# Conditioning rows of two mixers: from TensorE in the mixers to GpSimd in the feed-forwards, with VectorE's loads on SyncE's queue

## The chip, the cores and the metric

The kernel runs on one core of one Trainium2 chip. The metric is device time in microseconds (us) of one execution. Engines: PE (TensorE), VectorE (DVE in the rows), ScalarE (ACT), GpSimd (POOL), and SyncE (SP), which only issues transfers. A 0.3% change is about what a measurement of this kernel can tell from none.

## What is computed

One step of a two-layer trunk over 384 tokens (128 context, 256 latent), width 1024, float32. Each layer is half a SwiGLU feed-forward, a mixer, and half a feed-forward. Layer 0's mixer is neighbourhood attention beside a Fourier mix, layer 1's a gated linear recurrence. Each of the six sub-layers is modulated:

```python
m = jax.nn.silu(cond) @ w + b          # ada_params: two conditions, w is 1024 x 9216 for each layer
shift, scale, gate = m[3*j], m[3*j+1], m[3*j+2]
h = rms_norm(x, g) * (1 + scale) + shift
x = x + 0.5 * gate * ((silu(a) * b) @ w2)   # with a, b = split(h @ w1); in a mixer: x + gate * mixer(h)
```

So ahead of each sub-layer three vectors of 1024 numbers are needed for each of the two conditions, and for these 9216 x 1024 weights of each layer are read. These are the conditioning rows.

## The kernel before

The program is written out by hand for each engine, in order, with semaphores. Stages follow each other: feed-forward (stage 0), attention mixer (1), feed-forward (2), feed-forward (3), recurrence mixer (4), feed-forward (5). Activations are kept transposed, 128 features on the partitions and 384 tokens along them.

**Weights.** All products are made in three parts (high by high, high by low, low by high). A weight chunk of 1 MB (w1 tiles) or 0.7 MB (w2 tiles) is loaded by SyncE into one of two buffers `w_raw`; ScalarE copies its high part to `w_hi` (`split_hi`, L579), VectorE subtracts to get `w_lo` (`split_lo`, L852), and PE multiplies. SyncE loads chunk n when VectorE has split chunk n-2 (L415). A feed-forward has 22 w1 tiles, then 8 w2 tiles of two chunks each. In w1 tile c VectorE first splits chunk c+2, then makes the gated product `g_raw` (L1022), then its part of the conditioning rows, then the low part of the hidden activations (L1033). PE is about one tile ahead of VectorE.

**Conditioning rows.** The 9216 columns of each layer are cut in pairs of 128-column blocks: 72 pairs in the two layers, a pair 1 MB of weights, loaded in two halves into `ada[0]`, `ada[1]`. Eight pairs are made at the start on PE. The others are made ahead of their use, in two ways. In feed-forwards VectorE makes a pair for two w1 tiles (or two w2 tiles): `ada_half` (L860 to L877) multiplies the 256 columns of each of four row blocks by the condition and adds them to `acc`, 8 instructions per half; PE turns `acc` (`ada_turn`, L1298), and VectorE sums and stores (`ada_sum`, L879). In mixers PE makes a pair as a product (`ada_rows`, L1307), VectorE copies it, PE turns it (`ada_step`, L1318). The table `n_pairs` (L324) is 15, 11, 15, 15, 4, 4 pairs by stage.

**Who loads the pairs.** GpSimd issues all loads of pairs (`load_pair`, L501) on its own queue. In a feed-forward each half waits until VectorE has used the same half of the pair before:

```python
pool.wait_ge(s_mac, 8 * (p - 1 - PAIRS_FIRST - rows_before[s]) + 4 * half + 4)
pool.dma_start(ada[half][:, :, :], ...).then_inc(s_adaw[half], 16)
```

Otherwise GpSimd does four selects on the attention bias (stage 1) and the block products and key sums of the recurrence (stage 4).

**Between stages** (`norm`): ScalarE squares, VectorE adds squares, PE means, then VectorE scales `xf` (L973), ScalarE makes `xh`, and VectorE the low part `xl` (L981); PE starts as these come.

Of the kernel before, what the change touches and what calls it, by code (L numbers as in the profile page):

```python
# [21 lines left out]
ALU = mybir.AluOpType  # L22
ACT = mybir.ActivationFunctionType
AX = mybir.AxisListType.X

P = 128
# [99 lines left out]
def build(nc, x_prompt, x_sample, cache_k, cache_v, state_hgrn, c, c_ctx, ada_w, ada_b, norm_g,  # L126
# [5 lines left out]
    with ExitStack() as ctx:  # L132
# [17 lines left out]
        asum = sb("asum", [P, 4])  # L150
        cst = sb("cst", [P, C_KEEP])
        vrow = sb("vrow", [P, 2, P])
# [47 lines left out]
        masks = at("masks", [P, LEVELS * P])  # L200
        assert arena[0] <= SBUF_END - QUADS * 512 * 4
        arena[0] = SBUF_END - QUADS * 512 * 4
        assert arena[0] >= nc.sbuf_base
        first_rows = at("first_rows", [2, QUADS * 512])

# [37 lines left out]
        s_rows = sem("ada_rows_summed")  # L243
        s_rowc = sem("ada_rows_copied")
        s_rowT = sem("ada_rows_turned")
# [57 lines left out]
        s_pl = sem("pool_step")  # L303
# [20 lines left out]
        n_pairs = [15, 11, 15, 15, 4, 4]  # L324
        pair_at = [PAIRS_FIRST + sum(n_pairs[:s]) for s in range(n_stages)]
        n_all = PAIRS_FIRST + sum(n_pairs)
        assert 2 * n_all == DEPTH * NMOD * KT

        norm_pairs = [PAIRS_FIRST + 12 * s for s in range(n_stages)]


        pending = [s > 0 and STAGES[s - 1][0] == "ffn" for s in range(n_stages)]
        rows_before = [sum(n_pairs[r] for r in range(s) if STAGES[r][0] != "ffn") for s in range(n_stages + 1)]
        for s in range(1, n_stages):
            assert norm_pairs[s] <= pair_at[s] - pending[s]
# [54 lines left out]
        def _(sp):  # L390
# [65 lines left out]

            for s, (kind, layer, j) in enumerate(STAGES):
                n0 = BASE[s]
                if kind == "ffn":
                    w1, w2 = ffn_w1[layer, j // 2], ffn_w2[layer, j // 2]  # L460
                    first = 0
                    if s == 0:
                        for slot in range(2):
                            load_w1(slot, slot, w1, slot * P)
                        first = 1
                    with sp.Fori(first, FT // 2) as i:
                        for slot in range(2):
                            load_w1(n0 + 2 * i + slot, slot, w1, (2 * i + slot) * P)
                    with sp.Fori(0, KT) as i:
                        for half in range(2):  # L470
                            load_w2(n0 + FT + 2 * i + half, half, w2, half, i * P)
# [26 lines left out]
        def _(pool):  # L498
            per_layer = NMOD * KT // 2

            def load_pair(p, layer, s):  # L501


                src = ada_w[layer].rearrange("(k p) n -> p k n", p=P)
                col = (p - layer * per_layer) * 256
                for half in range(2):
                    if s is None:
                        pass
                    elif STAGES[s][0] == "ffn":
                        pool.wait_ge(s_mac, 8 * (p - 1 - PAIRS_FIRST - rows_before[s]) + 4 * half + 4)  # L510
                    elif half == 0:
                        pool.wait_ge(s_rows, p - pair_at[s] + rows_before[s])
                    pool.dma_start(ada[half][:, :, :],  # L513
                                   src[:, half * 4:half * 4 + 4, bass.ds(col, 256)]).then_inc(s_adaw[half], 16)

            def load_pairs(s):

                first, end = pair_at[s] + 1, min(pair_at[s] + n_pairs[s] + 1, n_all)
                for a, b in ((first, min(end, per_layer)), (max(first, per_layer), end)):
                    if a < b:  # L520
                        with pool.Fori(a, b) as p:
                            load_pair(p, a // per_layer, s)

            load_pair(PAIRS_FIRST, 0, None)
            load_pairs(0)
# [15 lines left out]
            for i in range(n_pairs[1]):  # L541
                load_pair(pair_at[1] + i + 1, 0, 1)
                if i == 3:
                    pool.wait_ge(s_rpb, 16 * 2 * HEADS)
                if i in (3, 4, 5, 6):
                    window(i - 3)
            steps = [0]

            def link(ins):

                steps[0] += 1
                ins.then_inc(s_pl, 1)
                pool.wait_ge(s_pl, steps[0])

            def block_products(pair):
                b = pair % 2
                for d in range(2):
                    pool.wait_ge(s_dec, 2 * pair + d + 1)
                    for lv in range(LEVELS):
                        t = block_total(pair, d, lv).rearrange("p (n two) -> p n two", two=2)  # L560
                        link(nc.gpsimd.tensor_tensor(block_total(pair, d, lv + 1), t[:, :, 0], t[:, :, 1], ALU.mult))
# [4 lines left out]
            for s in range(2, n_stages):  # L566
                load_pairs(s)
# [273 lines left out]
        def _(dve):  # L841
# [13 lines left out]
            def add_bias(p, n, sums):  # L855
                nc.vector.tensor_tensor(prm[:, bass.ds(2 * p, 2 * n), :], sums,
                                        vt[:, bass.ds(V_ADAB + 2 * p, 2 * n)].unsqueeze(2).broadcast_to([P, 2 * n, 2]),
                                        ALU.add).then_inc(s_ada, n)

            def ada_half(p, half, s, first=False):  # L860

                at = p - PAIRS_FIRST - rows_before[s]
                if half == 0 and not first:
                    dve.wait_ge(s_adaT, at)
                dve.wait_ge(s_adaw[half], 16 * (p - PAIRS_FIRST) + 16)
# [13 lines left out]
            def ada_sum(p, s):  # L879

                at = p - PAIRS_FIRST - rows_before[s]
# [6 lines left out]
            def copy_rows(s, i):  # L888

                at = rows_before[s] + i  # L890
                dve.wait_ge(s_rows, at + 1)
                if at:
                    dve.wait_ge(s_rowT, at)
# [872 lines left out]
```

## Time and profile before

| | us |
|---|---|
| median of 3 runs | 1894.24 (1889.66 to 1894.31) |
| the profiled execution | 1890.31, its span 1888.6 |
| busy: PE, VectorE, ScalarE, GpSimd | 1765.3, 1162.5, 664.9, 135.8 |
| stages 0 to 5, about | 272, 212, 270, 270, 311, 274, with the ends and norms between them 30 to 53 each |

The span is the stretch from the first to the last instruction of the profiled execution. Busy times overlap, and neighbouring instructions of an engine are pipelined: a row can last some 0.1 us longer than the distance to the next start. Where an order in time is read, the distance between starts is what counts. In the rows, "<-" points from the operands to the result, and "[idle ... <-X]" gives the idle time ahead and what ended it.

### The profile page before, as it was taken

The page shows a single profiled execution, that of the slowest core. Times are in us where ns is not written, and L with a number is a line of the kernel's source. Part 1 is how long each engine was busy: PE and PEld are TensorE (multiplying, and loading weights), DVE is VectorE, ACT ScalarE, POOL GpSimd, SP SyncE. Part 2 cuts the span into 40 slices and gives each one's busy share as a digit, 9 for nine tenths or more (in the row PEclk, how much of TensorE's full clock was granted, in tenths as well). Part 3 has the DMA queues.
Part 4 walks back from the last instruction along what each step waited for, and adds up shares of the span by engine and source line. Part 5 has one row for each costly group of instructions (what it writes and reads, how often), then busy time and mean ns, then how long its engine had stood idle before and what let it go on. Part 6 is the DMA issues. An engine that isn't in the chain of part 4 may idle for free.

```text
span 1888.6 us, 26791 instructions
## 1 busy us (share of the span) xinstructions
PE 1765.3 (93%) x9814; PEld 1634.4 (87%) x9814; DVE 1162.5 (62%) x2002; ACT 664.9 (35%) x872; POOL 135.8 (7%) x196
## 2 busy tenths in 40 slices
PE   6799999899999899999799999899898877999997
PEld 2799999677657899999799999868898877999996
DVE  2687876722322778876878886646657557853334
ACT  2334322412221543422443432243453434434322
POOL 0000000022000000000000000012110100000000
PEclk9899999999658999999899999999999988999999
DMA  9266655475102366655466655643222203644341
GB/s 323 83 181 184 184 162 166 142 232 164 39 1 68 107 184 187 186 160 166 122 184 188 184 161 167 183 140 103 81 86 75 93 28 90 189 124 132 109 127 64
DMA packets 349009, 262.05 MB, mean 139 GB/s; under 512 B 15257, under 2 KB 326802, under 8 KB 348946
## 3 DMA queue, kind: packets, MB, share of 16 engines
q1 hardware_dynamic: 325746, 191.45, 34.8%
q0 software_dynamic: 18432, 67.12, 11.2%
q10 hardware_dynamic: 4768, 2.62, 0.5%
q8 instruction: 42, 0.69, 0.2%
q14 instruction: 21, 0.17, 0.0%
HBM read 258.01 MB, written 3.15 MB: 138 GB/s over the span
## 4 chain that ended last, share of the span: by engine, by line
PE 86%; DVE 7%; issue 2%; SPq 2%; DMA 2%; ACT 1%; POOL 0%; ACTq 0%; DVEq 0%
PE bank L1285 24%; PE bank L1287 23%; PE bank L1286 23%; PE bank L1625 3%; PE bank L1314 2%; DVE xf L973 2%; PE bank L1583 1%; DMA ada<-in_ada_w 1%; PE bank L1303 1%; PE bank L1366 1%; DVE xl L981 1%; DVE rr L964 1%; PE bank L1561 1%; PE bank L1558 1%; PE bank L1384 1%
## 5 line engine op out<-in xcount | busy, mean ns | idle before, releaser
L852 DVE TENSOR_TENSOR w_lo<-w_raw,w_hi 128x2048 fp32r<-128x2048 f32 (+1 forms) x188 | 389.1, 2070 | 453.9 <-ACT w_hi L579 452.4
L1285 PE MATMUL bank<-xh,w_hi 128*128 128x384 f32 x1664 | 563.9, 339 | 0.3 <-issue 0.3
L1286 PE MATMUL bank<-xl,w_hi 128*128 128x384 f32 x1664 | 557.4, 335 | 0.0
L1287 PE MATMUL bank<-xh,w_lo 128*128 128x384 f32 x1664 | 557.4, 335 | 0.0
L579 ACT ACTIVATE w_hi<-w_raw 128x2048 fp32r<-128x2048 f32 (+1 forms) x188 | 325.6, 1732 | 335.7 <-PE bank L1287 301.5
L1285 PEld LDWEIGHTS bank<-xh,w_hi 128*128 128x128 f32 x1664 | 313.7, 189 | 3.4 <-issue 3.4
L1286 PEld LDWEIGHTS bank<-xl,w_hi 128*128 128x128 f32 x1664 | 313.8, 189 | 0.0
L1287 PEld LDWEIGHTS bank<-xh,w_lo 128*128 128x128 f32 x1664 | 313.3, 188 | 0.0
L875 DVE SCALAR_TENSOR_TENSOR acc<-ada,cond,acc 128x256 f32<-128x256 f32 x686 | 301.9, 482 | 10.5
L1285 PE MATMUL bank<-gg,w_hi 128*128 128x384 f32 x768 | 260.8, 340 | 1.2 <-DVE gg L1129 1.2
L1287 PE MATMUL bank<-gg,w_lo 128*128 128x384 f32 x768 | 259.6, 338 | 0.0
L1286 PE MATMUL bank<-gg,w_hi 128*128 128x384 f32 x768 | 259.3, 338 | 0.0
L513 POOL DMA_DIRECT2D ada<-in_ada_w x128 | 96.0, 751 | 1346.2 <-DVE acc L875 1035.6
L1285 PEld LDWEIGHTS bank<-gg,w_hi 128*128 128x128 f32 x768 | 144.2, 188 | 2.3 <-DVE gg L1129 1.4
L1286 PEld LDWEIGHTS bank<-gg,w_hi 128*128 128x128 f32 x768 | 144.3, 188 | 0.0
L1287 PEld LDWEIGHTS bank<-gg,w_lo 128*128 128x128 f32 x768 | 144.2, 188 | 0.0
L624 ACT ACTIVATE gg<-g_raw 128x384 f32 (+1 forms) x88 | 46.2, 526 | 251.9 <-DVE g_raw L1022 251.9
L621 ACT ACTIVATE silu_a<-bank 128x384 f32<-128x384 f32 x88 | 43.2, 491 | 200.1 <-PE bank L1287 189.9
L1380 PE MATMUL bank<-xh,w_hi 128*128 128x384 f32 x96 | 40.0, 417 | 26.6 <-ACT xh L610 26.6
L1314 PE MATMUL bank<-ada,cond 128*2 128x256 f32 x240 | 54.5, 379 | 4.9 <-DMA ada<-in_ada_w 2.9
L1033 DVE TENSOR_TENSOR gg<-g_raw,gg 128x384 f32 (+1 forms) x88 | 48.8, 554 | 15.2 <-ACT gg L624 15.2
L1625 PE MATMUL bank<-xf 128*128 128x128 f32 x192 | 31.3, 322 | 24.4 <-issue 21.1
(183 smaller groups left out, 1723.7 us busy)
## 6 DMA issues: line engine op xcount, KB each, us to landing
w_raw<-in_ffn_w SPq DMA_DIRECT2D x176, 512.0 KB, 5.0
ada<-in_ada_w POOLq DMA_DIRECT2D x128, 512.0 KB, 4.0
w_raw<-in_mix_w_in SPq DMA_DIRECT2D x56, 512.0 KB, 4.6
w_raw<-in_ffn_w SPq DMA_DIRECT2D x64, 384.0 KB, 3.5
w_raw<-in_ffn_w SPq DMA_DIRECT2D x64, 320.0 KB, 3.9
first_ada<-in_ada_w SPq DMA_DIRECT2D x8, 1024.0 KB, 13.3
w_raw<-in_mix_w_out SPq DMA_DIRECT2D x16, 512.0 KB, 5.6
bias<-in_na_rpb SPq DMA_DIRECT2D x16, 96.0 KB, 6.6
```

Source lines behind the costliest of these rows:

```text
L513: pool.dma_start(ada[half][:, :, :], src[:, half * 4:half * 4 + 4, bass.ds(col, 256)]).then_inc(s_adaw[half], 16)
L579: nc.scalar.activation(w_hi[slot][:, 0:size], w_raw[slot][:, 0:size], ACT.Copy).then_inc(s_hi, 1)
L621: nc.scalar.activation(silu_a[slot][:, :], ps[2 * slot][:, 0:T], ACT.Silu).then_inc(s_sa, 1)
L624: nc.scalar.activation(gg[:, bass.ds(cc, 1), 0, :].rearrange("p a t -> p (a t)"), g_raw[slot][:, :], ACT.Copy).then_inc(s_gh, 1)
L852: nc.vector.tensor_tensor(w_lo[slot][:, 0:size], w_raw[slot][:, 0:size], w_hi[slot][:, 0:size].bitcast(F32), ALU.subtract).then_inc(s_lo, 1)
L875: ins = nc.vector.scalar_tensor_tensor(acc[:, cnd, :], ada[half][:, k, :], scalar, acc[:, cnd, :], ALU.mult, ALU.add)
L1033: nc.vector.tensor_tensor(gg[:, bass.ds(cc, 1), 1, :].rearrange("p a t -> p (a t)"), g_raw[slot][:, :], gg[:, bass.ds(cc, 1), 0, :].rearra ...
L1285: nc.tensor.matmul(out, ah, bh, start=first, stop=False)
L1286: nc.tensor.matmul(out, ah, bl, start=False, stop=False)
L1287: return nc.tensor.matmul(out, al, bh, start=False, stop=last)
L1314: last = nc.tensor.matmul(ps[7][0:2, 0:256], cond[:, k, :], ada[k // 4][:, k % 4, :], start=(k == 0), stop=(k == KT - 1))
L1625: last = nc.tensor.matmul(bank[:, cc * P:(cc + 1) * P], joint[lv % 2][:, h, cc * P:(cc + 1) * P], both_ways(qq, h, cc, lv), start=True, st ...
```

## The change

The mixers make no conditioning rows any more; `ada_rows`, `ada_step` and VectorE's copies are gone. Their 15 pairs, and three of VectorE's (it has 14, 14, 14, 4 instead of 15, 15, 15, 4), are made by GpSimd in feed-forwards: 12 in stage 0, 3 each in stages 2 and 3. GpSimd loads a pair into buffers of its own (`pada`), makes it with eight additions and products, PE turns it (`pool_turn`, in w1 tiles of even number from tile 6 on, then in w2 tiles), VectorE sums it (`pool_sum`). GpSimd starts the first pair of a stage when PE is done with the last stage, and ends a pair only when the pair before is turned. The loads of VectorE's pairs move to SyncE's queue, between the weight chunks. VectorE's last tile of a feed-forward makes no conditioning rows any more.

```diff
-        n_pairs = [15, 11, 15, 15, 4, 4]
+        n_pairs = [14, 0, 14, 14, 0, 4]
+        pool_pairs = [12, 0, 3, 3, 0, 0]
+        POOL_LAG = 3
...
+            def load_half(p, half, s, p_first):
...
+                if not (isinstance(p, int) and p == PAIRS_FIRST):
+                    sp.wait_ge(s_mac, 8 * (p - 1 - PAIRS_FIRST - pool_before[s]) + 4 * half + 4)
+                sp.dma_start(ada[half][:, :, :],
...
+                    def w1_steps(a, b, loads, turn):
+                        for x, y in split_layers(a, b, pair_at[s]) if loads else ((a, b),):
+                            with sp.Fori(x, y) as i:
+                                for slot in range(2):
+                                    load_w1(n0 + 2 * i + slot, slot, w1, (2 * i + slot) * P)
+                                    if loads:
+                                        load_half(pair_at[s] + i, slot, s, x + pair_at[s])
...
+                    for d in range(KT):
+                        for half in range(2):
+                            load_w2(n0 + FT + 2 * d + half, half, w2, half, d * P)
+                        if d % 2 == 1 and n_w1 + d // 2 < n_pairs[s]:
+                            for half in range(2):
+                                load_half(pair_at[s] + n_w1 + d // 2, half, s, pair_at[s] + n_w1 + d // 2)
...
+            def add_products(n, more):
+                if n:
+                    pool.wait_ge(s_pm, n)
                 for half in range(2):
+                    pool.wait_ge(s_pw[half], 16 * (n + 1))
+                    for cnd in range(2):
+                        scalar = cond[:, 4 * half:4 * half + 4, cnd].unsqueeze(2).broadcast_to([P, KT // 2, 256])
+                        if half == 0:
+                            ins = nc.gpsimd.tensor_tensor(pprod[:, cnd, :, :], pada[half][:, :, :], scalar, ALU.mult)
+                            if cnd == 1:
+                                chain(ins)
+                        else:
+                            chain(nc.gpsimd.tensor_tensor(ptmp[:, :, :], pada[half][:, :, :], scalar, ALU.mult))
+                            chain(nc.gpsimd.tensor_tensor(pprod[:, cnd, :, :], pprod[:, cnd, :, :], ptmp[:, :, :], ALU.add))
+                    if more:
+                        load_half(n + 1, half)
+                chain(nc.gpsimd.tensor_tensor(pprod[:, :, 0:2, :], pprod[:, :, 0:2, :], pprod[:, :, 2:4, :], ALU.add))
+                if n:
+                    pool.wait_ge(s_pT, n)
+                nc.gpsimd.tensor_tensor(pacc[:, :, :], pprod[:, :, 0, :], pprod[:, :, 1, :], ALU.add).then_inc(s_pm, 1)
...
+            def stage_pairs(s):
+                if pool_pairs[s]:
+                    if s:
+                        pool.wait_ge(s_used, BASE[s])
...
                     if size:
                         split_lo(n + 2, 0, size)
                     if last:
-                        ada_part()
                         sum_squares(s + 1)
...
+            def pool_turn(n):
+                pe.wait_ge(s_pm, n + 1)
...
             def norm(m):
-                if 0 < m < n_stages and not pending[m]:
-                    pe.wait_ge(s_ada, pair_at[m])
+                if m and pool_before[m]:
+                    pe.wait_ge(s_adp, pool_before[m])
...
-                if m < n_stages and STAGES[m][0] != "ffn":
-
-                    ada_turn(pair_at[m] - 1, m - 1)
-                    ada_rows(m, 0)
...
-                    ada_step(s, pair + i)
```

The order on SyncE's queue in the loop over w1 tiles, before. `w_lo_done` counts VectorE's splits.

```order
L417 ISA [waits w_lo_done]
L417 DMA w_raw0<-in_ffn_w1 128x8x128
L417 ISA
L417 DMA w_raw0<-in_ffn_w1 128x8x128
L417 ISA [waits w_lo_done]
L417 DMA w_raw1<-in_ffn_w1 128x8x128
L417 ISA
L417 DMA w_raw1<-in_ffn_w1 128x8x128
```

The same loop in the change. `ada_products_added` (`s_mac` in the code) counts VectorE's products of a pair.

```order
L432 ISA [waits w_lo_done]
L432 DMA w_raw0<-in_ffn_w1 128x8x128
L432 ISA
L432 DMA w_raw0<-in_ffn_w1 128x8x128
L484 ISA
L485 ISA [waits ada_products_added]
L485 DMA ada0<-in_ada_w 128x4x256
L432 ISA [waits w_lo_done]
L432 DMA w_raw1<-in_ffn_w1 128x8x128
L432 ISA
L432 DMA w_raw1<-in_ffn_w1 128x8x128
```

The load of half a pair, with its wait for VectorE's products, now stands between two weight chunks. The other half stands in the same way behind the second chunk.

The order on GpSimd in stage 0, one pair, in the change; before, its queue held only loads of pairs at this place.

```order
L574 TENSOR_TENSOR pprod_76<-pada0_74,cond 128x1024 [waits pool_ada_loaded0,pool_products_added]
L574 TENSOR_TENSOR pprod_76<-pada0_74,cond 128x1024
L563 DMA pada0_74<-in_ada_w 128x4x256 [waits pool_ada_step]
L578 TENSOR_TENSOR ptmp_77<-pada1_75,cond 128x1024 [waits pool_ada_loaded1]
L579 TENSOR_TENSOR pprod_76<-pprod_76,ptmp_77 128x1024 [waits pool_ada_step]
L578 TENSOR_TENSOR ptmp_77<-pada1_75,cond 128x1024 [waits pool_ada_step]
L579 TENSOR_TENSOR pprod_76<-pprod_76,ptmp_77 128x1024 [waits pool_ada_step]
L563 DMA pada1_75<-in_ada_w 128x4x256 [waits pool_ada_step]
L582 TENSOR_TENSOR pprod_76<-pprod_76 128x2x512
L585 TENSOR_TENSOR pacc_78<-pprod_76 128x512 [waits pool_turned,pool_ada_step]
```

Eight operations of GpSimd came in for each pair, and the loads of the next pair stand between them.

## Rows read from the trace of the kernel before

**Rows 1.** The page's busy times: engine, busy us, share of the span, instructions.
```profile
PE 1765.3 (93%) x9814; PEld 1634.4 (87%) x9814; DVE 1162.5 (62%) x2002; ACT 664.9 (35%) x872; POOL 135.8 (7%) x196
```

**Rows 2.** Stretch, us, busy PE, PEld, DVE, ACT, POOL (instructions), granted clock, DMA share, GB/s.
```profile
71.00:343.00 272.00, 272.00 (x1583) 271.51 (x1582) 203.80 (x356) 93.29 (x91) 20.96 (x28) 1.00 0.60 174
915.00:945.00 30.00, 19.71 (x82) 16.84 (x82) 24.54 (x51) 15.47 (x31) 1.50 (x2) 0.83 0.25 74
```

**Rows 3.** VectorE in order of time, inside w1: start us, us, what.
```profile
204.10 2.29 DVE L852 TENSOR_TENSOR w_lo<-w_raw,w_hi 128x2048 fp32r<-128x2048 f32 x1 [1.19 <-ACT w_hi L579]
206.77 3.62 DVE L875 SCALAR_TENSOR_TENSOR acc<-ada,cond,acc 128x256 f32<-128x256 f32 x8
212.42 2.29 DVE L852 TENSOR_TENSOR w_lo<-w_raw,w_hi 128x2048 fp32r<-128x2048 f32 x1 [1.55 <-ACT w_hi L579]
214.63 0.55 DVE L1022 TENSOR_TENSOR g_raw<-silu_a,bank 128x384 f32<-128x384 f32 x1
215.09 0.68 DVE L883 TENSOR_REDUCE asum<-bank 128x4 f32<-128x512 f32 x1
219.46 0.55 DVE L1033 TENSOR_TENSOR gg<-g_raw,gg 128x384 f32 x1
223.87 3.62 DVE L875 SCALAR_TENSOR_TENSOR acc<-ada,cond,acc 128x256 f32<-128x256 f32 x8
```

**Rows 4.** ScalarE in order of time, the same stretch.
```profile
210.48 1.91 ACT L579 ACTIVATE w_hi<-w_raw 128x2048 fp32r<-128x2048 f32 x1
219.25 1.91 ACT L579 ACTIVATE w_hi<-w_raw 128x2048 fp32r<-128x2048 f32 x1
```

**Rows 5.** SyncE's queue and GpSimd in order of time, the same stretch.
```profile
206.56 1.00 SPq L417 DMA_DIRECT2D w_raw<-in_ffn_w  x2
211.04 0.75 POOL L513 DMA_DIRECT2D ada<-in_ada_w  x1 [7.21 <-DVE acc L875]
```

**Rows 6.** The page's DMA issues: count, size of one, median us to landing.
```profile
w_raw<-in_ffn_w SPq DMA_DIRECT2D x176, 512.0 KB, 5.0
ada<-in_ada_w POOLq DMA_DIRECT2D x128, 512.0 KB, 4.0
```

**Rows 7.** GpSimd's costliest additions and products: count, busy us, mean ns.
```profile
L564 POOL TENSOR_TENSOR ksum<-hk 128x768 f32<-128x768 f32 x4 | 7.3, 1826 | 0.3
L561 POOL TENSOR_TENSOR tots<-hp 128x384 f32<-128x384 f32 x8 | 6.6, 827 | 165.9 <-ACT hk L751 165.7
```

**Rows 8.** GpSimd and VectorE in order of time, at three meetings.
```profile
408.08 2.46 POOL L536 TENSOR_SCALAR_AFFINE_SELECT bias<-bias 64x2304 f32<-64x2304 f32 x1
409.33 3.35 DVE L852 TENSOR_TENSOR w_lo<-w_raw,w_hi 128x2048 fp32r<-128x2048 f32 x1 [15.59 <-ACT w_hi L579]
...
1389.75 3.02 POOL L561 TENSOR_TENSOR tots<-tots 128x192 f32<-128x192 f32 x6
1402.15 2.15 POOL L561 TENSOR_TENSOR tots<-tots 128x192 f32<-128x192 f32 x6
1389.62 1.34 DVE L1173 TENSOR_TENSOR hk<-hk,tots 128x384 f32<-128x384 f32 x2 [0.71 <-ACT xf L767]
1289.34 1.02 DVE L1173 TENSOR_TENSOR hk<-hk,hp 128x384 f32<-128x384 f32 x2
```

**Rows 9.** VectorE at a stage's end, and first and last of a norm.
```profile
346.05 3.62 DVE L875 SCALAR_TENSOR_TENSOR acc<-ada,cond,acc 128x256 f32<-128x256 f32 x8
...
631.99 2.06 DVE L973 SCALAR_TENSOR_TENSOR xf<-x,mod_a,rr 128x128 f32<-128x128 f32 x6
640.55 2.06 DVE L981 SCALAR_TENSOR_TENSOR xl<-xf,prm,xh 128x128 fp32r<-128x128 f32 x6
```

**Rows 10.** PE's row products and their turns, all: busy us, mean ns, idle.
```profile
L1314 PE MATMUL bank<-ada,cond 128*2 128x256 f32 x240 | 54.5, 379 | 4.9 <-DMA ada<-in_ada_w 2.9 <-DVE prm L856 2.0
L1324 PE MATMUL bank<-cst,acc 2*128 2x2 f32 x30 | 4.2, 207 | 0.0
```

More of the change, by code:

```diff
@@ new lines, in add_products @@
+                    if more:
[8 more added lines that the diff above has]
+                        pool.wait_ge(s_used, BASE[s])
+                    first = pool_before[s]
+                    for half in range(2):
+                        load_half(first, half)
+                    for i in range(pool_pairs[s]):
+                        add_products(first + i, i + 1 < pool_pairs[s])
@@ L1014, in ffn, with w1_tile @@
                 n_w1 = min(n_pairs[s], FT // 2)
-                def w1_tile(cc, slot, size, p, last=0):
+                def w1_tile(cc, slot, size, p, last=0, by_pool=None):
                     n = n0 + cc
@@ L1024, in ada_part @@
                     def ada_part():
+                        if by_pool is not None and slot == 1:
+                            pool_sum(by_pool, s)
                         if p is not None:
@@ L1051, in ffn, with step @@
-                for slot in range(2):
-                    w1_tile(FT - 2 + slot, slot, HALF * P, pa + n_w1 - 1 if n_w1 == FT // 2 else None, s)
+                    w1_tile(slot, slot, KT * 256, pa, None)
+                n_pool = min(pool_pairs[s], FT // 2 - POOL_LAG)
+                marks = sorted({1, POOL_LAG, POOL_LAG + n_pool, n_w1, min(n_w1 + 1, FT // 2), FT // 2 - 1, FT // 2})
+                for a, b in zip(marks, marks[1:]):
+                    def step(i, size):
+                        by_pool = pool_before[s] + i - POOL_LAG if POOL_LAG <= a < POOL_LAG + n_pool else None
+                        for slot in range(2):
+                            if a == n_w1 and slot == 0:
+                                ada_sum(pa + n_w1 - 1, s)
+                            w1_tile(2 * i + slot, slot, size, pa + i if a < n_w1 else None, s, by_pool)
+                    if a == FT // 2 - 1:
+                        step(a, HALF * P)
+                    else:
+                        with dve.Fori(a, b) as i:
+                            step(i, KT * 256)
@@ L1072, in w2_tile @@
                     residual(d, ps[4 + e])
[L1073 to L1077 removed]
+                    ada_part()
+                for i in range(KT // 2):
                     for e in range(2):
[L1079 to L1082 removed]
+                        last = i == KT // 2 - 1 and e == 1
+                        w2_tile(2 * i + e, e, chunk_size(BASE[s + 1]) if last else HALF * P, i, last)
             def next_lo(n):
@@ L1425, in out_products, with out_projection @@
                     last.then_inc(s_used, 1)
-            def out_projection(s, n, parts, pair, ahead=0):
+            def out_projection(s, n, parts, ahead=0):
                 for i in range(4):
@@ L1440, in ffn, with w1_tile @@
                 n_w1 = min(n_pairs[s], FT // 2)
-                def w1_tile(cc, slot, first, guard, turn=None):
+                def w1_tile(cc, slot, first, guard, turn=None, by_pool=None):
                     if guard:
@@ L1456, in w1_tile @@
                                 ada_turn(*turn)
+                            if by_pool is not None and k == 2:
+                                pool_turn(by_pool)
                             for e in range(2):
@@ L1481, in w2_tile @@
                                 ada_turn(*turn)
+                            if by_pool is not None and half == 0 and kk == 4:
+                                pool_turn(by_pool)
                             last = mm3(bank[:, 0:T], wtile(half, kk, P, 0, P), hidden(half * HALF + kk),
@@ L1596, in mix0 @@
                 pe.wait_ge(s_at, 4)
[L1597 removed]
+                out_projection(s, n0 + 8, hidden)
             def mix1(s):
```

251 lines of the change are left out of this document (106 added, 145 removed).

## The prediction

> **What bounds the kernel now.** I read the page's busy times of the engines first, then the table by stage, then the order of time of VectorE, ScalarE, SyncE and GpSimd inside one pair of feed-forward tiles. They show GpSimd at 7% and VectorE at 62% [rows 1]; the share is a mean over stages, so the stage table decides. In the first feed-forward PE is busy for all 272 us at a granted clock of 1.00 (2.4 GHz), and VectorE for 204 us of it [rows 2]: PE sets the pace, and VectorE has a quarter of its time free. A step of two w1 tiles lasts 223.87 - 206.77 = 17.1 us [rows 3], 8.55 us a tile. What matters for the change is how early a weight chunk comes: SyncE issues it at 206.56, just after the split of the chunk it overwrites; its second half goes out 0.5 us later and lands about 5 us after that [rows 5, 6], at 212.1. ScalarE reads it at 219.25, in the next split of that slot (the one at 210.48 is the other slot's) [rows 4]. So a chunk lands 7 us early, and that is all the cover there is.
>
> **What is taken away.** PE loses the 15 pairs of row products and their turns: 54.5 us + 4.2 us, and 4.9 us of idle before them [rows 10], 63.6 us. The first product group of each mixer (16 of 240 matmuls, 3.6 us) ran while PE waited for the norm, so 7.2 us come off: 56 us. At three stage ends VectorE does eight products of 3.6 us ahead of the sum of squares [rows 9]; they leave the last tile: 3 x 3.6 = 11 us. Together **-67 us**. That VectorE has three pairs fewer in the feed-forwards is free either way, as PE is the bound there.
>
> **What SyncE's queue now waits for.** The load of a half of VectorE's pair p waits until VectorE has used that half of pair p-1. GpSimd made this wait with nothing behind it. On SyncE it stands between weight chunk m and chunk m+1, and it ends in VectorE's tile m-2. Chunk m+1 is the first thing that VectorE (after ScalarE) needs in tile m-1. So the two-deep prefetch is gone: tile m-1 cannot begin before tile m-2's products end and a load has been issued and landed. The old issue shows the moment: GpSimd's load goes out at 211.04, right behind the product group that ends at 210.39 [rows 3, 5]. In the new order the chunk issued at 206.56 would follow the product group that ends at 219.46, 13 us later, against 7 us of cover: about 6 us late. After that each tile starts the next one, as a loop:
> - wait to issue 0.17 us (206.39 to 206.56), the ada half's issue and the chunk's first, 0.5 us each (two in 1.00 us), then 5.0 us from the second to landing: 6.2 us alone [rows 3, 5, 6]; with 512 KB of ada ahead in the same transfer queue I take 6.7. Bounds: 5.2 (if the ada half costs nothing) and 7.5.
> - ScalarE's split, 210.48 to 212.42: 1.94 us, and 0.1 us to see the landing [rows 3, 4].
> - VectorE's split, 212.42 to 214.63: 2.21; gating product to 215.09: 0.46.
> - products: 215.09 to 219.46, 4.37 us in the even tile (with the sum of the pair before); 3.62 us in the odd one, from 206.77 [rows 3].
>
> Even 15.8, odd 15.0, mean 15.4 us a tile against 8.55: **+6.8 us**. The wait stands before chunks 3 to 22 in three feed-forwards (14 pairs) and before 3 to 8 in the last (4 pairs). The first of these makes PE late by only 2.5 us: a product group that ends at 210.39 gives a split chunk at 210.39 + 6.7 + 0.1 + 1.94 + 2.21 = 221.3, and PE is free for it at about 218.8, 0.4 us before ScalarE's split at 219.25 [rows 4]. So 3 x (2.5 + 19 x 6.8) + (2.5 + 5 x 6.8) = **+432 us**. With the bounds (5.3 and 7.6 us a tile) 330 to 480. In the w2 part the wait ends before the next chunk is due, and costs nothing. PE then works 8.5 of 15.4 us; around a norm, where it also pauses, the granted clock is 0.83 on average [rows 2]. At 1.2 GHz a tile would take 17 us, at most 1.7 us over the loop; I add nothing.
>
> **What GpSimd's arithmetic costs VectorE.** A pair is seven operations of 1024 elements a partition and one of 512. The row nearest to them took 1.826 us for 768 (contiguous, two inputs), another 0.827 us for 384 [rows 7]: in proportion 2.2 and 2.4 us, and by the slope between the two 2.5; I take 2.4, by the row nearest in size: 7 x 2.4 + 1.2 = 18.0 us a pair. Eighteen pairs would be nothing if they ran beside VectorE. They don't: where GpSimd's select (408.08 to 410.54) stood in the way, VectorE's split took 3.35 us and not 2.29; where VectorE multiplied keys, six small GpSimd products took 3.02 us and not 2.15, and the two VectorE ones 1.34 and not 1.02 [rows 8]. Each waits for the other's whole instruction, and they take turns. The Trainium skill says the same (SBUF — State Buffer, Who interferes with whom): a VectorE instruction with two SBUF inputs and a GpSimd instruction that reads SBUF exclude each other for the whole instruction; this rule speaks against the change. By the skill's GPSIMD Engine Reference (section 3.1, 4497 ns for 2048 elements) an operation would be an estimated 2.25 us, and the term below 6% smaller.
>
> No row shows the products on `acc` (two SBUF inputs, two-operation form) against GpSimd: below, they cost nothing; above, all of the 18 x 18.0 = 324 us is added. I take them to wait like the split and the key products, which also read two SBUF inputs, and place them:
> - Norms. 32 scalings and low parts follow each other without a gap, 631.99 to 642.6 [rows 9]. GpSimd starts at the stage's beginning and has pair 0 and all but the last operation of pair 1 to do before PE's first turn. Of these 15, 13 meet the norm in the first stage (30 us) and 14 in each of the two others (32 us), at the head of the chain: +94 us.
> - Steps 3 to 10 of the first stage: one pair per step, released by PE's turn 3 us into a tile. About half its operations meet products (three waits, 6 us), the split (1.6 us) and the odd tile's products and the extra row sum (2 us); the others run while VectorE waits for its chunk: 9.7 x 8 = 78 us.
> - The third pair of the two later stages, 11 us each: 22 us. Two pairs in w2, where VectorE has slack: 10 us.
>
> Together **+204 us**. The mixers' few GpSimd operations stay as they are.
>
> **Sum.** 1890.3 (the profiled execution, 0.2% under the median of 1894.24) - 67 + 432 + 204 = 2459: **2460 us**. Its own range goes half the way to each bound, the loop 381 to 456 and the shared access 102 to 264: 2305 to 2545.
>
> **Rivals.**
> - *The loop holds, but the products do not wait for GpSimd.* For: GpSimd's part is far from the rows that show exclusion. Against: three kinds of VectorE rows show it. 1890 - 67 + 432 = 2255 us. Chance 0.15.
> - *The chunks still come in time, only the shared access costs.* Then VectorE is the bound where GpSimd works: per step 2 splits x 2.21, 14 products x 0.45 and 2 subtractions x 0.5 = 11.7 us [rows 3], and 18.0 us of GpSimd, 29.7 against 17.1: 8 x 12.6 = 101, norms 94, the rest 38: 1890 - 67 + 233 = 2056 us. Against: the wait stands ahead of the chunk in program order. The Trainium skill (DMA: Bandwidth & Descriptors, Issuing engines are not separate DMA queues) would make the move of the loads cost nothing, as all queues share the engines; that is about transfers, and the wait of the issuing engine is another thing. Chance 0.08.
> - *Faster.* The loads' move and GpSimd's work are both hidden: 1890 - 67 = 1823 us. This holds if chunks land before VectorE's split falls due, so if the loop came to under 8.55 us, and GpSimd takes no turns. The removed rows, which are certain, speak for it. Chance 0.07.
> - *Worse*: all of GpSimd's 324 us on the path, and the loop at its upper bound: over 2600 us. Chance 0.04.
>
> **Numbers.** The forecast has 0.66. The range 2200 to 2600 takes in the forecast and the first rival, and leaves out 0.2. Faster by over 0.3% (what a measurement of this kernel can tell from no change): 0.07; within it 0.01; slower 0.92.
>
> **What would show it.** In the w1 tiles of the three large feed-forwards ScalarE's split should wait for the DMA of its chunk, some 7 us a tile, PE busy a little over half, a step at 31 us, and at about 40 us where GpSimd works. In the last feed-forward only the first eight tiles or so stretch. GpSimd's operations should take 2.4 us alone and up to 2 us more where VectorE splits; VectorE's products, 0.45 us now, up to 2.9 us. Norms with GpSimd beside them should take about 40 us and not 10. Mixers should lose 55 us or so. The forecast is wrong if chunks still land before the split falls due, or if products keep 0.45 us beside a working GpSimd.

## The result, and the profile after

The changed kernel takes 2540.68 us (median of 4 runs, 2538.41 to 2543.04), the kernel before 1894.28 us beside it: a ratio of 1.342, with a 95% interval of 1.339 to 1.344. It is slower by 646 us. The forecast was 2460 us, its range 2200 to 2600.

The page's busy times of the kernel after (engine, busy us, share of the span, instructions; the profiled execution took 2543.04 us, its span is 2541.2):

```profile
PE 1884.8 (74%) x9604; PEld 1759.7 (69%) x9604; DVE 1348.6 (53%) x1954; ACT 668.4 (26%) x872; POOL 375.5 (15%) x248
```

No engine is busier than 74%, against 93% for PE before [rows 1]: the kernel waits. Where, the table by stage tells (from one norm to the next: stretch, us, then busy PE, PEld, DVE, ACT, POOL, granted clock, DMA share, GB/s). Shown are the first feed-forward, the attention mixer and the last feed-forward:

```profile
62.00:629.00 567.00, 350.76 (x1694) 334.51 (x1694) 358.22 (x414) 109.70 (x119) 215.03 (x115) 0.78 0.36 106
629.00:868.00 239.00, 220.53 (x990) 175.35 (x990) 85.37 (x180) 68.07 (x136) 16.03 (x7) 0.77 0.26 76
...
2192.00:2541.00 349.00, 302.65 (x1630) 297.10 (x1630) 154.98 (x222) 105.15 (x117) 0.00 (x0) 0.93 0.37 104
```

PE works 351 of 567 us in the first feed-forward, at a granted clock of 0.78; before, behind the norm, it worked all of 272 us at 1.00 [rows 2]. Measured from the first scaling of one norm to that of the next, the six stages last 567, 240, 489, 491, 343 and 349 us; before they lasted 301, 271, 299, 301, 354 and 302. So +266, -31, +190, +190, -11 and +47 us: the mixers win a little, every feed-forward loses. DMA is busy for a third of the time, against 0.60 before [rows 2], so its bandwidth is not what is short.

The list of waits names what PE, ScalarE and VectorE waited for (in total, times, longest):

```profile
DVE w_lo L919 <- ACT w_hi L646: 952.0, 143, 21.7
ACT w_hi L646 <- DMA w_raw<-in_ffn_w: 681.8, 68, 30.5
...
PE bank L1342 <- DVE g_raw L1080: 261.2, 49, 7.8
...
PE bank L1372 <- DVE psum L958: 144.8, 11, 14.6
```

Sixty-eight times ScalarE's split waits for its weight chunk to land: that is the wait foreseen. The last line was not foreseen: PE's turn of a pair of GpSimd's waits for VectorE's row sum of the pair before.

**The loop.** VectorE, ScalarE and SyncE in order of time in the third feed-forward, where GpSimd is idle (start us, us, what):

```profile
1171.24 2.29 DVE L919 TENSOR_TENSOR w_lo<-w_raw,w_hi 128x2048 fp32r<-128x2048 f32 x1 [8.74 <-ACT w_hi L646]
...
1173.91 3.63 DVE L942 SCALAR_TENSOR_TENSOR acc<-ada,cond,acc 128x256 f32<-128x256 f32 x8
1177.46 0.55 DVE L1093 TENSOR_TENSOR gg<-g_raw,gg 128x384 f32 x1
1187.41 2.29 DVE L919 TENSOR_TENSOR w_lo<-w_raw,w_hi 128x2048 fp32r<-128x2048 f32 x1 [9.40 <-ACT w_hi L646]
...
1194.46 0.55 DVE L1093 TENSOR_TENSOR gg<-g_raw,gg 128x384 f32 x1
1203.89 2.29 DVE L919 TENSOR_TENSOR w_lo<-w_raw,w_hi 128x2048 fp32r<-128x2048 f32 x1 [8.88 <-ACT w_hi L646]
...
1185.47 1.91 ACT L646 ACTIVATE w_hi<-w_raw 128x2048 fp32r<-128x2048 f32 x1 [9.01 <-DMA w_raw<-in_ffn_w]
...
1201.95 1.91 ACT L646 ACTIVATE w_hi<-w_raw 128x2048 fp32r<-128x2048 f32 x1 [10.76 <-DMA w_raw<-in_ffn_w]
...
1177.71 0.37 SPq L485 DMA_DIRECT2D ada<-in_ada_w  x1
1178.62 1.00 SPq L432 DMA_DIRECT2D w_raw<-in_ffn_w  x2
1194.73 0.37 SPq L485 DMA_DIRECT2D ada<-in_ada_w  x1
1195.38 1.00 SPq L432 DMA_DIRECT2D w_raw<-in_ffn_w  x2
```

The products end at 1177.46; only then SyncE issues the half pair (1177.71) and behind it the weight chunk (1178.62). ScalarE starts on the chunk at 1185.47, VectorE at 1187.41. Before, the chunk was issued right behind the split and landed 7 us early [rows 3 to 6]. From split to split it is now 16.2 us, in the next tile 16.5, against 8.55.

**The shared access.** The same view where GpSimd works (first feed-forward), and at its norm:

```profile
185.78 3.68 DVE L919 TENSOR_TENSOR w_lo<-w_raw,w_hi 128x2048 fp32r<-128x2048 f32 x1 [9.52 <-ACT w_hi L646]
...
189.85 9.47 DVE L942 SCALAR_TENSOR_TENSOR acc<-ada,cond,acc 128x256 f32<-128x256 f32 x8
...
182.99 1.91 POOL L578 TENSOR_TENSOR ptmp<-pada,cond 128x1024 f32<-128x1024 f32 x1
184.98 2.34 POOL L579 TENSOR_TENSOR pprod<-pprod,ptmp 128x1024 f32<-128x1024 f32 x1
187.40 3.83 POOL L578 TENSOR_TENSOR ptmp<-pada,cond 128x1024 f32<-128x1024 f32 x1
...
61.83 11.82 DVE L1031 SCALAR_TENSOR_TENSOR xf<-x,mod_a,rr 128x128 f32<-128x128 f32 x6
```

Eight products take 9.47 us and not 3.62 [rows 3], the split 3.68 and not 2.29, GpSimd's product beside the split 3.83 where it takes 1.91 alone (182.99, while VectorE waits); six scalings take 11.82 us and not 2.06 [rows 9]. The whole norm runs from 61.83 to 97.7, 36 us against 10.6. By form, all the products and the two costliest operations of GpSimd (count, busy us, mean ns):

```profile
L942 DVE SCALAR_TENSOR_TENSOR acc<-ada,cond,acc 128x256 f32<-128x256 f32 x644 | 375.3, 624 | 9.8
...
L579 POOL TENSOR_TENSOR pprod<-pprod,ptmp 128x1024 f32<-128x1024 f32 x36 | 90.7, 2519 | 2.8
L578 POOL TENSOR_TENSOR ptmp<-pada,cond 128x1024 f32<-128x1024 f32 x36 | 74.9, 2082 | 2.0
```

### The profile page after: what moved, and what is told of

It reads as the page before. It is cut to its first block, busy times and chain, and to the rows that moved or that the text cites. A ratio compares the mean times of both kernels' runs of the same rounds, so it can differ in the third digit from the quotient of the medians.

```text
span 2541.2 us, 25624 instructions
## 1 busy us (share of the span) xinstructions
PE 1884.8 (74%) x9604; PEld 1759.7 (69%) x9604; DVE 1348.6 (53%) x1954; ACT 668.4 (26%) x872; POOL 375.5 (15%) x248
## 4 chain that ended last, share of the span: by engine, by line
PE 38%; DVE 20%; DMA 17%; issue 13%; ACT 7%; SPq 5%; DVEq 1%; ACTq 0%
DMA w_raw<-in_ffn_w 16%; PE bank L1342 10%; PE bank L1343 9%; PE bank L1344 9%; DVE acc L942 7%; ACT w_hi L646 6%; DVE xf L1031 3%; DVE xl L1039 2%; SPq L432 2%; PE bank L1664 2%; DVE g_raw L1080 2%; DVE w_lo L919 1%; SPq L485 1%; PE bank L1622 1%; DVE asum L950 1%
## 5 line engine op out<-in xcount | busy, mean ns | idle before, releaser
L1342 PE MATMUL bank<-xh,w_hi 128*128 128x384 f32 x1664 | 625.0, 376 | 261.2 <-DVE g_raw L1080 261.2
L1343 PE MATMUL bank<-xl,w_hi 128*128 128x384 f32 x1664 | 606.1, 364 | 0.0
L1344 PE MATMUL bank<-xh,w_lo 128*128 128x384 f32 x1664 | 603.8, 363 | 0.0
L1342 PEld LDWEIGHTS bank<-xh,w_hi 128*128 128x128 f32 x1664 | 353.8, 213 | 276.6 <-DVE w_lo L919 276.6
L942 DVE SCALAR_TENSOR_TENSOR acc<-ada,cond,acc 128x256 f32<-128x256 f32 x644 | 375.3, 624 | 9.8
L1343 PEld LDWEIGHTS bank<-xl,w_hi 128*128 128x128 f32 x1664 | 353.4, 212 | 0.0
L1344 PEld LDWEIGHTS bank<-xh,w_lo 128*128 128x128 f32 x1664 | 350.2, 210 | 0.0
L1372 PE MATMUL bank<-cst,pacc 128*128 128x128 f32 x72 | 17.6, 393 | 152.2 <-DVE psum L958 144.8
L1422 PE MATMUL bank<-xh,w_hi 128*128 128x384 f32 x96 | 49.4, 514 | 104.6 <-ACT xh L677 104.6
L563 POOL DMA_DIRECT2D pada<-in_ada_w x36 | 28.4, 790 | 555.7 <-PE bank L1344 494.8
L1422 PEld LDWEIGHTS bank<-xh,w_hi 128*128 128x128 f32 x96 | 26.7, 278 | 119.9 <-ACT xh L677 78.3
L585 POOL TENSOR_TENSOR pacc<-pprod 128x512 f32<-128x512 f32 x18 | 23.7, 1318 | 525.3 <-PE bank L1372 525.1
```

The costliest lines, as they stand in the source:

```text
L942: ins = nc.vector.scalar_tensor_tensor(acc[:, cnd, :], ada[half][:, k, :], scalar, acc[:, cnd, :], ALU.mult, ALU.add)
L1342: nc.tensor.matmul(out, ah, bh, start=first, stop=False)
L1343: nc.tensor.matmul(out, ah, bl, start=False, stop=False)
L1344: return nc.tensor.matmul(out, al, bh, start=False, stop=last)
L1422: nc.tensor.matmul(out, w, xh[:, k, :], start=(k == 0 and w is ws[e][0]), stop=False)
```

## The experiments

The theory: a loop through SyncE's queue (+432 us), and GpSimd's reads of SBUF (the memory that holds the tiles) against VectorE's two-operand instructions (+204). Each is taken out alone, then both.

**1. The loads two chunks later.** VectorE's half pair is issued behind the weight chunk of a tile that comes two tiles later, so that its wait has always ended.

```diff
-                                        load_half(pair_at[s] + i, slot, s, x + pair_at[s])
+                                        load_half(pair_at[s] + i - 1, slot, s, x + pair_at[s] - 1)
```

> The change, with one edit on SyncE's queue: the load of each half pair stands two weight chunks later, so that its wait ends before the next chunk is due. Theory (the wait in SyncE's queue holds the chunks back, a loop of 16.4 us a tile as measured): the loop goes, 3 x (2.5 + 19 x 7.9) + (2.5 + 5 x 7.9) = 500 us less, about 2050 us; tiles without GpSimd beside them are back at 8.3 to 8.8 us, steps with GpSimd at about 30 us instead of 42. Rival (GpSimd's work makes nearly all of the loss, the queue little): 2450 us or more, tiles without GpSimd still near 16 us.

Measured: 2079.14 us (2078.21 to 2080.06), 462 us less. ScalarE's waits for weight chunks in the feed-forwards are gone but for two:

```profile
ACT w_hi L650 <- DMA w_raw<-in_ffn_w: 32.8, 2, 31.3
```

Tiles without GpSimd are back at 8.3 to 8.8 us from split to split. The same loads, on the same queue, with the same wait: only what stands behind the wait has changed. The loop is shown, and taking it out gives back some seven tenths of the loss (462 of 646 us). That is 38 us less than expected; the part on the prediction says why.

**2. GpSimd's arithmetic left out.** One fill stands in place of its eight operations.

```diff
-                            chain(nc.gpsimd.tensor_tensor(ptmp[:, :, :], pada[half][:, :, :], scalar, ALU.mult))
...
-                nc.gpsimd.tensor_tensor(pacc[:, :, :], pprod[:, :, 0, :], pprod[:, :, 1, :], ALU.add).then_inc(s_pm, 1)
+                nc.gpsimd.memset(pacc[:, :, :], 0.0).then_inc(s_pm, 1)
```

> The change, with GpSimd's eight additions and products of a pair left out; a fill of its sum with zeros stands for them, so 18 of the 72 pairs of conditioning rows are not computed. Loads, PE's turns and VectorE's row sums stay. Theory (GpSimd's operations hold VectorE's and VectorE's hold GpSimd's): 204 us by the prediction's terms, so about 2330 us; steps of the first feed-forward fall from 42 to about 33 us, the norms ahead of stages 0, 2 and 3 from 34 or more to 10 us. Rival (the longer steps come from PE, which in its turn waits for the row sum of the pair before): steps stay near 42 us, 2480 us or more, and only the norms get shorter.

Measured: 2377.39 us (2375.74 to 2380.81), 163 us less than after. From the split ahead of a norm to the next one it is 34.5, 23.3 and 21.3 us in the three stages with GpSimd (60.0, 51.5 and 50.5 with its arithmetic, 33.8, 23.7 and 26.5 before). The arithmetic is shown to cost 163 us with the loop; 47 more than expected stay.

**3. Both.**

> Both edits: half pairs loaded two chunks later on SyncE's queue, and GpSimd's additions and products left out (18 pairs of conditioning rows not computed). Theory (these two are all of the loss): the prediction's 1890 - 67 = 1823 us, all w1 tiles at 8.3 to 8.8 us. Rival (something else in the change costs too, such as PE's turns waiting for a row sum, or transfers in one queue): over 1860 us.

Measured: 1911.15 us (1903.43 to 1914.02). The theory would have 1823, so some 90 us are not in the theory; the rival had named such a cost. In stage 0 one tile of each step in which PE turns a pair of GpSimd's takes 14 to 15 us, the others 8.8. The list of waits:

```profile
PE bank L1366 <- DVE psum L952: 40.6, 11, 3.7
```

PE turns pair n in its even tile, once the row sum of pair n-1 has freed the bank; VectorE makes that sum in its odd tile, which runs beside this very tile of PE.

**4. The row sum in the even tile**, first without the arithmetic.

```diff
-                        if by_pool is not None and slot == 1:
+                        if by_pool is not None and slot == 0:
                             pool_sum(by_pool, s)
```

> The later loads and the fill in place of GpSimd's arithmetic, as in the run before that had both (the conditioning values of 18 pairs are left out), and VectorE now takes the row sum of GpSimd's pair in its even tile instead of its odd one. Theory: what was left there (1911 us, against 1823 forecast) is PE, in the even tile of each of GpSimd's pairs, waiting for VectorE's row sum of the pair before, which ran beside that same tile of PE; 11 waits of 3.7 us at PE, and step tiles of 14 to 15 us where 8.8 stand without a turn, 5 to 6 us each: 11 x 5.5 = 60 us go, about 1850 us. Rival: the third cost is the transposes and the row sums themselves; then their place does not matter and the time stays at 1900 to 1911.

Measured: 1839.65 us (1837.88 to 1844.01), ratio to the kernel before 0.973 (0.971 to 0.974). The wait is no longer in the list, all tiles of the step take 8.8 us, and the 71 us are more than the 60 expected. The wait for the row sum is shown. This is what the change leaves when GpSimd costs nothing and the queue does not hold the chunks up: the six stages last 299, 240, 295, 295, 342 and 302 us.

**5. The same with the arithmetic.**

> The changed kernel with the later loads and with VectorE's row sum of GpSimd's pair in the even tile; nothing is left out. Theory: the wait for the row sum (55.6 us at PE, 11 times, with the later loads alone) goes here too, and the costs add: 2079 - 11 x 4 to 5.5 = 2020 to 2035 us. Rival: with GpSimd's arithmetic beside it VectorE itself is the bound in those steps (28.4 us for two tiles), and the sum is only moved within its own time: 2065 us or more.

Measured: 2077.85 us (2077.58 to 2080.26), 1 us under the run with the later loads alone. The time is the rival's, but by stage it is two effects that cancel. Stages 2 and 3 last 340.2 and 341.0 us in place of 351.5 each: two tiles of 14.3 us in each are back at 8.8, as in run 4. Stage 0 lasts 447.4 us in place of 427.8: its steps with GpSimd take 29.4 to 29.9 us in place of 28.4, and from its last full-size split to the next stage's first it is 145.1 us in place of 133.6. So only in the steps of stage 0 does the wait for the row sum lie within the arithmetic's cost. Why the end of stage 0 grew by 11.5 us was not tried, nor was the early sum in stages 2 and 3 alone. VectorE, GpSimd and PE in order of time in one step of stage 0 show what bounds it:

```profile
209.04 15.15 DVE L946 SCALAR_TENSOR_TENSOR acc<-ada,cond,acc 128x256 f32<-128x256 f32 x8
...
209.89 4.00 POOL L578 TENSOR_TENSOR pprod<-pada,cond 128x1024 f32<-128x1024 f32 x2
214.99 1.91 POOL L582 TENSOR_TENSOR ptmp<-pada,cond 128x1024 f32<-128x1024 f32 x1
216.98 2.41 POOL L583 TENSOR_TENSOR pprod<-pprod,ptmp 128x1024 f32<-128x1024 f32 x1
...
224.32 1.11 PE L1364 MATMUL bank<-cst,acc 128*128 128x128 f32 x4 [9.63 <-DVE acc L946]
```

Eight products of 0.45 us last 15.15 us, one for about each operation of GpSimd, while GpSimd keeps its own pace (4.00 us for two, 1.91, 2.41). PE waits 9.63 us for them. In this trace 89 of the 644 products with two operands run beside an operation of GpSimd, 2.06 us each; the others take 0.48. The arithmetic now costs 2077.85 - 1839.65 = 238 us.

**6. Which property of GpSimd's work does it.** Eight fills, nearly as long as the operations (1.8 us each), in their place. They write SBUF and read nothing:

```diff
+                    for _ in range(4):
+                        chain(nc.gpsimd.memset(pprod[:, :, :, :], 0.0))
```

> The run with the later loads and no arithmetic of GpSimd (1911 us), with eight fills of 128x2048 put where its eight operations stood, chained like them (the conditioning values of 18 pairs are left out). A fill of 128x512 took 528 ns, so eight of four times the size keep GpSimd busy for about 17 us a pair, as its arithmetic did; but they read nothing from SBUF. Theory (what keeps the engines apart is GpSimd's reading): 1911 us, at most 1930, norms of 34.5, 23 and 21 us, and VectorE's products at their undisturbed 0.45 us. Rival (any long GpSimd operation in SBUF holds VectorE's two-operand ones up): as with the arithmetic, 2079 us, over 2040.

Measured: 1916.77 us (1915.53 to 1920.28), 6 us more than without them (1911.15), where the arithmetic had cost 168. By form:

```profile
L938 DVE SCALAR_TENSOR_TENSOR acc<-ada,cond,acc 128x256 f32<-128x256 f32 x644 | 283.5, 482 | 9.8
L936 DVE TENSOR_SCALAR acc<-ada,cond 128x256 f32<-128x256 f32 x92 | 57.0, 660 | 0.1
...
L576 POOL MEMSET pprod<- 128x2048 f32 x144 | 261.7, 1817 | 18.4 <-DMA pada<-in_ada_w 11.1
```

GpSimd is busy 262 us more and the products keep their 482 ns, also the 132 of them that run beside a fill. What holds VectorE's two-operand instructions up is GpSimd's reading, not its being busy. One thing was not expected: the products' first instruction, which has one operand in SBUF and a scalar, takes 660 ns on average and not 350. The 26 that run beside a fill take 1.45 us, the other 66 keep 0.35; all of it is 29 us, and the time rose by 6. GpSimd's reading operations do the same to it: in run 5 it never met one and kept 350 ns, in run 7 below six of them did and took 2.04 us each. First the two behind a fill here, then the first two of run 7:

```profile
182.24 2.40 DVE L936 TENSOR_SCALAR acc<-ada,cond 128x256 f32<-128x256 f32 x2
...
81.56 4.01 DVE L945 TENSOR_SCALAR acc<-ada,cond 128x256 f32<-128x256 f32 x2
```

The Trainium skill (SBUF — State Buffer, Who interferes with whom) has both halves: a VectorE instruction with two SBUF inputs contends with a GpSimd instruction that reads SBUF and not with one that only writes it; one that runs in a two-port mode, as the scalar form can, contends with GpSimd without that limit. These rows agree.

**7. GpSimd starts behind the norm.** It waits for the stage's first tile on PE.

```diff
+                    pool.wait_ge(s_used, BASE[s] + 1)
                     for i in range(pool_pairs[s]):
```

> The kernel with the later loads and the early row sum, and GpSimd begins a stage's products only when PE is through the stage's first tile, that is behind the norm; nothing is left out. Theory: the long norm is GpSimd's work beside VectorE's two-operand instructions and nothing else, so the gap from the first split to the second comes back from 60, 53 and 51 us to 34.5, 23.3 and 21.3, 85 us; what GpSimd did in the norm falls in w1 tiles, some one and a half pairs a stage at about 8 us, 35 us: net 40 to 60 us under the run with the early row sum alone. Rival: the norm is long for another reason (conditioning rows that come late, the first loads): then the gaps stay and the time is that of the run alone or more.

Measured: 2058.44 us (2055.52 to 2061.18), 19 us less than run 5. The gaps at the norm are back to 34.2, 23.1 and 21.3 us, so the theory of the norm's length holds. But the next three tiles take 21.7, 16.1 and some 11 us: nearly all of it only moved on to the products. The net of 40 to 60 us was missed.

**8. VectorE adds in PSUM.** PSUM is the memory that PE writes its results to. If two operands in SBUF are the cause, then products that read their sum from PSUM are free. Bank 7 is idle between a row sum and the next turn.

```diff
-                            ins = nc.vector.scalar_tensor_tensor(acc[:, cnd, :], ada[half][:, k, :], scalar,
-                                                                 acc[:, cnd, :], ALU.mult, ALU.add)
+                            ins = nc.vector.scalar_tensor_tensor(acc[:, cnd, :] if at_k == KT - 1 else part,
+                                                                 ada[half][:, k, :], scalar, part, ALU.mult, ALU.add)
```

Here `part` is `ps[7][:, cnd * 256:cnd * 256 + 256]`.

> The kernel with the later loads and the early row sum (2078 us), and VectorE adds its products up in PSUM bank 7, which is free between two turns, and writes SBUF only with the last of them: each of the 14 additions of a step but for the operand from ada reads PSUM and no second operand from SBUF. Nothing is left out. Theory: what keeps VectorE waiting is having two operands in SBUF against a GpSimd operation that reads SBUF. Then the products keep 0.45 us beside GpSimd; the split, the subtraction and the norm still take turns. Against the run without arithmetic (1840) the run with it loses 94 us in eight steps of the first stage, 27 us in its w2 part, 13 us in each of two later stages and 86 us in norms; of the first three, four fifths are products: 2078 - 0.8 x 147 = 1960 us (1935 to 1990). Rival: any long VectorE instruction that touches SBUF waits; then nothing changes: 2060 or more.

Measured: 1974.94 us (1974.31 to 1980.68), 103 us less than run 5. With the start behind the norm as well:

> The same, and GpSimd begins a stage's products only behind the norm, as in the run that gained 19 us by it. Nothing is left out. Theory: that run gained little because what left the norm (85 us) fell on the products in the first w1 tiles; with the products out of GpSimd's way it costs next to nothing there, and the 86 us of the norms go: 1960 - 75 = 1885 us (1860 to 1910), about the time of the kernel before. Rival: GpSimd's 16 us a pair delay VectorE wherever they lie: 1940 us or more.

Measured: 1909.93 us (1905.07 to 1911.48), ratio 1.008 (1.006 to 1.011). Both theories hold, the second at the very end of its range. In this trace 198 of the products that keep their sum in PSUM run beside an operation of GpSimd and take 485 ns; the other 354 take 486. One step of the second kernel, in order of time:

```profile
178.71 4.04 DVE L924 TENSOR_TENSOR w_lo<-w_raw,w_hi 128x2048 fp32r<-128x2048 f32 x1 [0.28 <-ACT w_hi L651]
...
187.82 2.71 DVE L948 SCALAR_TENSOR_TENSOR bank<-ada,cond,bank 128x256 f32<-128x256 f32 x6
190.44 2.94 DVE L1099 TENSOR_TENSOR gg<-g_raw,gg 128x384 f32 x1
...
180.66 4.34 POOL L583 TENSOR_TENSOR pprod<-pprod,ptmp 128x1024 f32<-128x1024 f32 x1
...
187.06 2.40 POOL L583 TENSOR_TENSOR pprod<-pprod,ptmp 128x1024 f32<-128x1024 f32 x1
```

Beside the same operation of GpSimd the six products keep 2.71 us, with GpSimd at 2.40, while the split (two operands in SBUF) takes 4.04 with GpSimd at 4.34. The subtraction `gg`, also with two in SBUF, takes 2.94 us and not 0.55. What is left over run 4, 70 us, is by these rows mostly these two and GpSimd's own pace, which no run took out: a step of stage 0 takes 8.1 + 14.6 = 22.7 us, which is what one pair takes GpSimd there (178.68 to 201.41), against 17.6.

**9. The part that needs no GpSimd.** In the kernel before, the last tile of a feed-forward now sums the squares before its last products, as the change has it (there without any products).

```diff
                     if last:
-                        ada_part()
                         sum_squares(s + 1)
...
                     residual(d, ps[4 + e])
-                    if not last:
-                        ada_part()
+                    ada_part()
```

> The kernel before, with one edit: in the last tile of a feed-forward VectorE adds the squares and the residual first and makes its half pair after them. Theory (the eight products of 3.6 us stand in the chain at three stage ends): 1894 - 11 = 1883 us, ratio 0.994. Rival (the products only move behind, into the norm that waits for them): 1894 us, ratio 1.000 within 0.002.

Measured: 1880.22 us (1878.14 to 1883.29) beside 1893.42 for the kernel before. One of the eleven runs of the kernel before had come in at 1851.74 us, the others at 1890 to 1897, so the two were measured once more:

> The kernel before with the sum of squares put ahead of the last products at each feed-forward's end, once more in five rounds: 1880 us again, 0.7% under the kernel before (1876 to 1885). Rival: the first comparison, in which one run of the kernel before came in at 1852, was chance; then the two are within 0.3% of each other.

Measured: 1881.14 us (1876.19 to 1886.06), ratio 0.994 (0.992 to 0.996); here all eleven runs of the kernel before lie at 1889.83 to 1897.03. The three stages that end so last 3.7, 3.8 and 3.0 us less in the first profile. By its median it is the fastest complete version here, faster than both kernels.

## Why the prediction was right

The sign and both mechanisms were right, and the time is 3% over the forecast. That the size came so near is in part luck: three misses made the forecast too low (30 us of the loop, 71 of the row sum's wait, which had no term, and 13 of removed work that was not gained), and one made it too high (36 us of shared access). The terms, against what the runs give:

- **Taken away, -67.** Run 4 has the change without its two costs and without the wait of run 3: 1839.65 - 1894.16 = -54.5 us. The mixers gave 31 and 12 us there, 43 where 56 stood; the three feed-forwards that end without products gave 11 together, and the stage ends 10.5 in run 9, where 11 stood. In the attention mixer the 990 matmuls that stay take 220 us of PE's time and not 217, at a granted clock of 0.78 and not 0.84: that is 3 of the 13 us. Where the others went was not tried.
- **The loop, +432.** Taking it out gave 462. The step mis-sized was "5.0 us from the second to landing ... I take 6.7". From the products' end to ScalarE's start it is 8.0 us in the rows above (1177.46 to 1185.47) and 7.5 in the next tile, where 6.8 stood. The median landing went from 5.0 us [rows 6] to 5.6, with the half pair just ahead of it, and the chunk's first issue came 0.91 us behind the half pair's, in the next tile 0.65, where 0.5 stood. In run 1, with the same loads and no half pair just ahead, it is 5.0 again. So a tile takes 16.2 to 16.5 us and not 15.4; with 7.9 us too many a tile the prediction's sum gives the 500 us that run 1 expected. Where GpSimd works less than that came back, as other waits take the loop's place: a step of stage 0 fell by some 14 us and the third pairs' steps by 7 to 8, where two tiles stand for 15.8, and the two tiles with a row sum in each later stage by 3 to 4, where 7.9 stand. The term of 2.5 us for each stage's first late tile was too small: in the last feed-forward, without GpSimd, that tile is 8 us late like the others, and the stage loses 47 us where 36.5 stood. That the loop would not reach the last feed-forward's later tiles held: there six tiles take 16.0 to 17.7 us, and after three of 7.2 to 10.0 the later ones 8.3.
- **Shared access, +204.** Run 2 gave 163. The norms: 25.5, 28.2 and 29.2 us, 83 where 94 stood. Eight steps: 41.9 against 34.8 us without the arithmetic, 57 where 78 stood. The third pairs about 13, where 22 stood; w2 12, where 10 stood. Three waits of the eight products (6 us) were taken; the row shows 9.47 - 3.62 = 5.9. What was too dear, by the rows, is the number of meetings: with the loop VectorE waits 9 us a tile for its chunk, and more of GpSimd's work falls there than was taken; 57 of the 644 products ran beside an operation of GpSimd, against 89 in run 5. An operation took 1.97 to 2.52 us on average, where 2.4 stood.
- **Not in the prediction: the turn waits for the row sum.** The prediction said that a pair is "released by PE's turn 3 us into a tile" and did not ask what PE's turn waits for, though the order of PE and of VectorE shows it. Run 3 against run 4: 71 us without the arithmetic. With it and without the loop 1 us, which is 22 us gained in the later stages and 20 lost in the first.
- **The sum.** From 1839.65: +71 for the row sum, +168 for the arithmetic (run 1 against run 3), +462 for the loop make the 2540.68. Taken out in another order the parts have other sizes (the arithmetic 163, 168 or 238), so it is one way of counting; the loop's hardly changes, 462 with the arithmetic and 466 without, both with the row sum in its late place.
- **The clock.** The granted clock was 0.78 in the first feed-forward, where PE worked 62% of the time. Nothing had been added for it. The same 1694 matmuls kept PE busy for 351 us there and for 292 us in run 4, at 0.99. The wait list gives PE's idle time to VectorE; with the chunks in time (run 1) the clock there was 0.86 and the tiles without GpSimd were back at 8.3 to 8.8 us. What the clock alone costs on the path was not tried.

The rivals: run 2 is the kernel in which the loop stands and GpSimd costs nothing, and it took 2377 us where 2255 stood; run 1 is the one with the shared access alone, 2079 where 2056 stood. "Faster", 1823, is run 4, 1840. Each was sized within 6%.

## What to carry to other kernels

A semaphore wait on a queue that issues transfers holds up every transfer behind it; place a load so that its wait has long ended when the queue comes to it, and count from the wait's end to the landing of what stands behind. Before giving GpSimd elementwise work beside a busy VectorE, count VectorE's instructions with two operands in SBUF, and move one of them to PSUM where a bank is free. When PE takes a result in one tile and another engine frees the bank in the next, look which of PE's tiles the freeing runs beside. When a change leaves the total as it was, read it by stage before saying that it does nothing.

## What the hardware showed that was not expected

- Side by side, GpSimd's chained reads and VectorE's two-operand instructions go about one for one: in run 5 eight products went from 3.62 to 15.15 us, while GpSimd's operations beside them stayed at 1.9 to 2.4. In these rows the engine with the short instructions pays; beside the long split GpSimd's operation was the one to wait (4.34 us for 2.40).
- With the sum in PSUM a product takes 485 ns (478 where it writes SBUF), as with it in SBUF (482): moving the operand cost these products nothing, and took 103 us off a kernel with GpSimd beside it. The first product, without a sum to add, took 479 in place of 350 ns.
- Fills of GpSimd leave two-operand instructions alone (482 ns) and hold up the one-operand scalar form: 1.45 us beside a fill, 0.35 alone. Reading operations hold it up too (2.04 us in run 7).
